# Angles behind the second half of the first norm, a later fetch of the positions, and column sums by pairs of feature runs

## The chip, the cores and the metric

The kernel runs on one NeuronCore of a Trainium2 chip. The metric is device time in microseconds (us), the median of the runs. Engines: PE (TensorE; PEld is its weight load), DVE (VectorE), ACT (ScalarE), POOL (GpSimd) and SP (SyncE). "ACTq" and "SPq" are the engines' own instruction queues where they issue a DMA.

## What is computed

One decoder layer on 512 tokens of width 1024, in float32. Ahead of the first matrix products stands an adaptive norm, and some of the projected heads are rotated by an angle per position:

```python
mod = silu(c) @ w_ada[l] + b_ada[l]                      # six vectors of 1024
shift1, scale1, gate1, shift2, scale2, gate2 = split(mod, 6)
h = rms_norm(x, g_pre_mix[l]) * (1.0 + scale1) + shift1
mix = hybrid_mixer(h, positions, w_in[l], w_out[l])      # q, k rotated by rope(positions)
x = x + gate1 * rms_norm(mix, g_post_mix[l])
...                                                       # then a mixture of 32 experts, top 2
```

`positions` are 512 integers. The angles are positions times 32 (or 64) frequencies, reduced to one turn, and their sine and cosine are the tables `trig[0]` (heads of 64) and `trig[1]` (heads of 128).

## The kernel before, in words

Each engine runs a program of its own, and semaphores join them; nothing is reordered within an engine. The change lies in the first 60 us.

**Loads.** SP issues the constants, four blocks of `x`, then (`first`, L676) two halves of the columns of `w_ada` that give shift1 and scale1. A half is 8 DMAs of 512 KB in four pieces, `FIRST_LANDED`. Behind each half comes half of the weights of the first five projection units (`first_units`, L681 and L682, signal `FIRST_HALVES`). ACT issues small loads, the last of them the positions, spread over 128 partitions (L1278).

**Row norm.** ACT squares the four blocks of x (L1293), takes a root (L1295, `rooted`), DVE inverts it (L1598), ACT scales the blocks into `xn` (L1298), and PE transposes them (L866) into PSUM banks, one for each of the 8 runs k of 128 features.

**First norm.** DVE works out the angles (`reduce_angles(0)`, `finish_angles(0)`, L1594 to L1588), then, half by half, eight steps that add `w_ada` rows times silu(c) into `accA` (`first_sums`, L1551 and L1553, signal `ada_done`). PE sums `accA` over the partitions with one-column matmuls (`sum_first`, L855, signal `modA_done`). DVE adds the bias and makes `gs1`, `sh1` (`first_norm`, L1564 to L1566, signal `gs_ready`). Then the transposed runs are scaled into `hT`: even k by ACT (L1315), odd k by DVE (L1570). `warm` (L862) are matmuls without a use that PE runs between other work: 6 calls before the first column sums and 2 behind them.

**First units.** Five projection units run side by side in banks 0 to 4: four of `qi` (L809) and `kw` (L807), run by run of k. The second column sums stand in PE's program within the fourth run. Next come the `ka` units: unit `ka` 0 uses the bank of `qi` 1, and `ka` 2 that of `ka` 0. Within `ka` 0, `turn_weights_back` (L839) waits for `kw_out`, a copy that ACT makes (L1328) behind the swaps of all four `qi` units.

**Rotation.** For every unit, in order: ACT waits for the unit and copies its halves crosswise (`swap`, L1334, four copies; from the third unit on it waits for POOL to have finished the unit two before). DVE multiplies by the cosine (L1617, signal `rope_ab`, which frees the PSUM bank) once the swap is done. POOL multiplies by the sine and adds (L2111, L2114, signal `roped`). Both DVE and POOL wait for both tables (`trig_ready`), which ACT makes in `sines` (L1284, L1286). Between the rotations DVE adds rows of the next `w_ada` chunk (L1535), and behind `kw` it makes the angles of the second table.

Behind the last scaling of `hT` ACT issues four DMAs for later rows (L1317 to L1320), and only then does it come to the first swap.

Of the kernel before, what the change touches and what calls it, by code (L numbers as in the profile page):

```python
# [21 lines left out]
P = 128  # L22
D = 1024
S = 512
NB = S // P
KD = D // P
# [52 lines left out]
ALU = mybir.AluOpType  # L79
# [89 lines left out]
class Plan:  # L169

    def __init__(self):
        self.bank, self.before, last = {}, {}, {}
        self.tp, self.sc, self.rope, self.unit, self.scores = {}, {}, {}, {}, 0
        self.v = {}

        def use(name, bank, width=1):
            self.bank[name] = bank
            self.before[name] = [last[b] for b in range(bank, bank + width) if b in last]
            for b in range(bank, bank + width):  # L180
                last[b] = name

        def turn(name):
            self.tp[name] = len(self.tp)
            use(name, 2 + self.tp[name] % 2)

        def score(name, counted=True):
            if counted:
                self.sc[name] = len(self.sc)
            use(name, 4 + self.scores % 2)  # L190
            self.scores += 1

        def step(*name):
            self.steps.append(name)

        self.steps = []
        use(("modA",), 6)
        for k in range(KD):
            self.tp[("x", k)] = k
            use(("x", k), (5, 7, 4, 3, 5, 7, 5, 7)[k])  # L200
        units = PROJECTED
        idx_from, att_from, ret_from = units.index(("ka", 1)), units.index(("va", 0)), units.index(("gr", 0))
        for n, (s, b) in enumerate(units):
            name = ("unit", s, b)
            if (s, b) == ("ka", 0):
                use(("kwback",), 7)
            self.unit[name] = n
            use(name, n if (s, b) in FIRST_UNITS_IN else n % 2)
            step(*name)
            if s in TURNED:  # L210
                self.rope[name] = len(self.rope)
            if s in ("vr", "va"):
                self.v[name] = len(self.v)
            for i in range(2 * (n - idx_from), 2 * (n - idx_from) + 2):
                if 0 <= i < len(IHEADS):
                    score(("idx",) + IHEADS[i])
                    step("idx", *IHEADS[i])
            a = 2 * (n - att_from)
            if 0 <= a - 4 < len(AHEADS):
                if (a - 4) % HEADS == 0:  # L220
                    use(("atto", (a - 4) // HEADS), 6)
                step("pv", a - 4)
            for u in (a - 2, a - 1):
                if 0 <= u < len(AHEADS):
                    turn(("pt", u))
                    step("pt", u)
            for u in (a, a + 1):
                if 0 <= u < len(AHEADS):
                    score(("att", u))
                    step("att", u)  # L230
            if ret_from <= n < ret_from + RHEADS:
                self.retention_in(n - ret_from, use)
            if ret_from < n <= ret_from + RHEADS:
                self.retention_out(n - ret_from - 1, use)
            if s == "gr":
                step("gate", b)
            step("sums", s, b)
            if 0 <= a < len(AHEADS):
                step("even", a)
            step("keys", s)  # L240
            if s in ("ka", "va", "kr") and b == NB - 1:
                m = {"ka": 2, "va": 3, "kr": 4}[s]
                if m == 2:
                    use(("MOD", m, 0), 2)
                    use(("MOD", m, 1), 3)
                else:
                    use(("MOD", m, 0), 7)
                    score(("MOD", m, 1), False)
                step("MOD", m)
        self.retention_out(RHEADS - 1, use)  # L250
        step("RETN")
        step("OUT")
        for b in range(NB):
            turn(("rett", b))
        for b in range(NB):
            use(("wout", b), (4, 6, 0, 4)[b], 2)
        use(("MOD", 5, 0), 0)
        use(("MOD", 5, 1), 1)
        for b in range(NB):
            turn(("h2", b, 0))  # L260
            turn(("h2", b, 1))
        for b in range(NB):
            use(("router", b), 6 + b % 2)
        use(("rank",), 5)
        use(("early",), 4)
        use(("table",), 7)
# [12 lines left out]
def build(nc, t, out):  # L279
# [3 lines left out]
    with ExitStack() as ctx:  # L283
# [191 lines left out]
        def prow(ap, n):  # L475
            return ap.broadcast_to([P, n])
# [3 lines left out]
        def bank(use):  # L480
            return ps[plan.bank[use]]

        def read_out(use):
# [12 lines left out]
            if kind == "unit":  # L496
                return g_ready, use[2] + 1
            return {"modA": lambda: (gs_ready, 4),
                    "router": lambda: (lg_ready, use[1] + 1),
                    "MOD": lambda: (mod_ready, 2 * (use[1] - 2) + use[2] + 1),  # L500
                    "idx": lambda: (relu_ready, IHEADS.index(use[1:]) + 1),
# [7 lines left out]
        def take(pe, use):  # L509
            for earlier in plan.before[use]:  # L510
                pe.wait_ge(*read_out(earlier))
            return ps[plan.bank[use]]
# [287 lines left out]
        def _(pe):  # L800
# [48 lines left out]
            def sum_first(half):  # L849

                pe.wait_ge(ada_done, half + 1)
                o = bank(("modA",))
                for m in range(2):
                    for k in range(half * FIRST_K, (half + 1) * FIRST_K):
                        mm = pe.matmul(o[:, m * KD + k:m * KD + k + 1], accA[:, m, k * P:(k + 1) * P], ones[:, 0:1],  # L855
                                       start=True, stop=True)
                mm.then_inc(modA_done, 1)

            def warm(n):

# [411 lines left out]
        def _(act):  # L1272
# [2 lines left out]
            act.dma_start(raw_rows[0:KD, :], t["g_pre_mix"].rearrange("l (k p) -> (l k) p", p=P)).then_inc(pre_in, 16)  # L1275
            act.dma_start(raw_rows[KD:3 * KD, :],
                          t["b_ada"].rearrange("l (k p) -> (l k) p", p=P)[0:2 * KD, :]).then_inc(pre_in, 16)
            act.dma_start(posi, prow(t["positions"], S)).then_inc(pos_in, 16)  # L1278
            act.wait_ge(c_in, 16)
            a.activation(ctmp[:, 0:8], cc, ACT.Exp, scale=-1.0).then_inc(c_exp, 1)  # L1280

# [9 lines left out]
            for b in range(NB):  # L1291
                act.wait_ge(rows_in[b], 16)
                a.activation(xn[:, b, :], x3[:, b, :], ACT.Square, accum_out=ss1[:, b:b + 1]).then_inc(x_ss, 1)  # L1293
            act.wait_ge(x_ss, NB)
            a.activation(r1, ss1, ACT.Sqrt, bias=eps, scale=1.0 / D).then_inc(rooted, 1)  # L1295
            act.wait_ge(x_r, 1)
            for b in range(NB):
                a.activation(xn[:, b, :], x3[:, b, :], ACT.Identity, bias=zero, scale=ss1[:, b:b + 1]).then_inc(x_n, 1)  # L1298
            sines(0)

            def bring(use, dst):

                act.wait_ge(tp_done, plan.tp[use] + 1)
# [4 lines left out]
                a.activation(dst, src, ACT.Copy).then_inc(evac, 1)  # L1308

            for half in range(2):
                act.wait_ge(gs_ready, 2 * half + 2)
                for k in range(half * FIRST_K, (half + 1) * FIRST_K, 2):
                    act.wait_ge(tp_done, k + 1)
                    a.activation(hT3[:, k, :], bank(("x", k))[:, :], ACT.Identity, bias=sh1[:, k:k + 1],  # L1315
                                 scale=gs1[:, k:k + 1]).then_inc(x_evA, 1)
            act.dma_start(G1, prow(t["g_post_mix"], D)).then_inc(post_in, 16)  # L1317
            act.dma_start(S2, prow(t["g_pre_ffn"], D)).then_inc(post_in, 16)
            act.dma_start(rb[:, 0:NG], prow(t["b_group"], NG)).then_inc(post_in, 16)
# [183 lines left out]
        def _(dve):  # L1503
# [52 lines left out]
                        link(ins)  # L1556
                ins.then_inc(ada_done, 1)

            def first_norm(half):

                at = slice(half * FIRST_K, (half + 1) * FIRST_K)
                o = bank(("modA",))
                dve.wait_ge(modA_done, half + 2)
                v.tensor_tensor(sh1[:, at], o[:, 0:KD][:, at], cb[:, 0:KD][:, at], ALU.add).then_inc(gs_ready, 1)  # L1564
                link(v.tensor_tensor(modA_s[:, at], o[:, KD:2 * KD][:, at], cb[:, KD:2 * KD][:, at], ALU.add))
                relay(v.scalar_tensor_tensor(out=gs1[:, at], in0=modA_s[:, at], scalar=1.0, in1=cg[:, at], op0=ALU.add,  # L1566
                                             op1=ALU.mult), gs_ready, 2 * half + 2)
                for k in range(half * FIRST_K + 1, (half + 1) * FIRST_K, 2):
                    dve.wait_ge(tp_done, k + 1)
                    v.tensor_scalar(hT3[:, k, :], bank(("x", k))[:, :], gs1[:, k:k + 1], sh1[:, k:k + 1], ALU.mult,  # L1570
                                    ALU.add).then_inc(x_evV, 1)

            def reduce_angles(n):

# [15 lines left out]
            dve.wait_ge(modA_done, 1)  # L1590
            link(v.tensor_copy(cgb, bank(("modA",))[:, 16:40]))
            dve.wait_ge(cst_in, 16)
            dve.wait_ge(pos_in, 16)
            link(v.tensor_copy(posf, posi))  # L1594
            reduce_angles(0)
            finish_angles(0)
            dve.wait_ge(rooted, 1)
            v.reciprocal(ss1, r1).then_inc(x_r, 1)  # L1598
            for half in range(2):
                first_sums(half)  # L1600
                first_norm(half)

            def rotate(s):

# [621 lines left out]
```

## Time and profile before

| what | us |
|---|---|
| median of 3 runs | 667.65 |
| lowest and highest | 667.1, 668.76 |
| the profiled execution | 668.33 |
| its span in the trace | 666.4 |
| busy: PE, DVE, ACT, POOL | 626.2, 375.0, 206.1, 101.8 |

The profiled execution is 1.9 us longer than its span, and 0.7 us longer than the median. The page's chain is followed back from the last instruction: at each step to what released it, or to the instruction before it on its engine.

### The profile page before, as it was taken

The numbers are of one execution on the slowest core, as the hardware profiler recorded it, in microseconds if no ns is written. First come the engines' busy times: TensorE is split into PE (matmuls) and PEld (weight loads), VectorE is DVE, ScalarE is ACT, GpSimd is POOL, SyncE is SP. The second block draws the span as 40 slices with busy tenths as digits, with TensorE's granted clock in tenths as the row PEclk, the third lists the DMA queues.
The fourth block names the chain that finished last, engine by engine and source line by source line (L and its number), as shares of the span: only waits on it lengthen the run. The fifth ranks groups of instructions, "written<-read, shape, count | busy, mean of one in ns | idle before, by whom it ended". The sixth has DMA issues, their size and how long they took to land.

```text
span 666.4 us, 7075 instructions
## 1 busy us (share of the span) xinstructions
PE 626.2 (94%) x2391; PEld 294.7 (44%) x2391; DVE 375.0 (56%) x710; ACT 206.1 (31%) x410; POOL 101.8 (15%) x96
## 2 busy tenths in 40 slices
PE   3899999999999999999999999899999999979992
PEld 2664444343444444455644465434344443423330
DVE  3857968999886773246861459833233242322056
ACT  4506434434244545421121251113122121211023
POOL 1006533300233221000000001111211212110001
PEclk9799999999999999999999998999999999998997
DMA  9996552513407053060298656999999999999997
GB/s 310 382 382 221 216 177 75 183 70 99 155 0 253 1 195 122 18 243 31 98 385 338 232 190 228 329 383 421 418 423 418 420 420 420 417 419 413 408 411 160
DMA packets 51701, 174.70 MB, mean 262 GB/s; under 512 B 9528, under 2 KB 9680, under 8 KB 40784
## 3 DMA queue, kind: packets, MB, share of 16 engines
q1 hardware_dynamic: 44448, 160.26, 62.0%
q0 software_dynamic: 6160, 12.10, 5.7%
q10 hardware_dynamic: 1056, 1.87, 0.8%
q8 instruction: 20, 0.33, 0.2%
q14 instruction: 17, 0.14, 0.1%
HBM read 168.43 MB, written 15.21 MB: 276 GB/s over the span
## 4 chain that ended last, share of the span: by engine, by line
PE 74%; DVE 13%; DMA 5%; issue 4%; ACT 2%; SPq 1%; ACTq 0%; DVEq 0%; POOLq 0%
PE psum L809 17%; PE psum L1131 15%; PE psum L1192 9%; PE psum L810 8%; PE psum L993 8%; DVE score L1632 2%; DMA ring<-in_w_down_exp 2%; PE psum L1104 2%; DVE sm L1631 2%; DVE score L1862 2%; DVE rows L1535 2%; PE psum L950 2%; PE psum L970 2%; PE psum L958 1%; PE psum L933 1%
## 5 line engine op out<-in xcount | busy, mean ns | idle before, releaser
L809 PE MATMUL psum<-hT,ring 128*128 128x512 f32 (+1 forms) x320 | 136.4, 578 | 0.5 <-ACT hT L1315 0.5
L1131 PE MATMUL psum<-ring,hT 128*64 128x512 f32 (+2 forms) x320 | 92.2, 594 | 2.0 <-DMA ring<-in_w_up_exp 1.7
L809 PEld LDWEIGHTS psum<-hT,ring 128*128 128x128 f32 x320 | 59.9, 191 | 69.9 <-issue 61.6
L810 PE MATMUL psum<-ring,hT 128*128 128x512 f32 x192 | 85.2, 597 | 0.0
L1983 DVE TENSOR_SCALAR work<-work 128x256 f32<-128x256 f32 x16 | 4.6, 291 | 101.8 <-PE psum L1141 76.0
L1334 ACT ACTIVATE both_bufs<-psum 32x512 f32<-32x512 f32 (+2 forms) x68 | 38.4, 564 | 61.6 <-PE psum L809 58.1
L1535 DVE SCALAR_TENSOR_TENSOR rows<-ring,sm,rows 128x512 f32<-128x512 f32 x64 | 56.1, 876 | 1.7
L810 PEld LDWEIGHTS psum<-ring,hT 128*128 128x128 f32 x192 | 35.6, 190 | 44.6 <-issue 44.2
L1131 PEld LDWEIGHTS psum<-ring,hT 128*64 128x64 f32 (+2 forms) x320 | 31.7, 142 | 49.0 <-issue 46.3
L1433 ACT ACTIVATE work<-psum 128x256 f32<-128x256 f32 x17 | 6.5, 384 | 146.9 <-PE psum L1131 146.9
L1192 PE MATMUL psum<-ring,work 128*64 128x512 f32 (+1 forms) x160 | 40.1, 598 | 0.7 <-ACT work L1439 0.7
L2158 POOL DMA_INDIRECT pair_rows<-work,pid_t x16 | 16.0, 1001 | 152.8 <-DVE work L1995 152.8
L1131 PE MATMUL psum<-both_bufs,hT 128*64 128x512 f32 x64 | 31.1, 644 | 3.4 <-issue 3.4
L1131 PE MATMUL psum<-xs,hT 128*64 128x512 f32 x64 | 31.2, 644 | 0.0
L1995 DVE TENSOR_SCALAR work<-psum,sinT 128x512 f32<-128x512 f32 x17 | 12.8, 751 | 29.8 <-PE psum L1192 25.3
L2111 POOL TENSOR_TENSOR both_bufs<-both_bufs 128x512 f32<-128x512 f32 (+1 forms) x13 | 17.2, 1320 | 80.7 <-ACT both_bufs L1334 80.7
L1985 DVE RECIPROCAL work<-work 128x256 f32<-128x256 f32 x16 | 28.1, 1753 | 0.5
L1131 PE MATMUL psum<-rows,hT 128*64 128x512 f32 x64 | 28.2, 593 | 0.0
L993 PE MATMUL psum<-ring,work 128*128 128x512 f32 x64 | 28.0, 592 | 0.0
L993 PE MATMUL psum<-ring,hT 128*128 128x512 f32 x64 | 28.0, 592 | 0.0
L1631 DVE MAX8 sm<-score 128x8 f32<-128x256 f32 (+2 forms) x48 | 26.7, 556 | 1.2
L1877 DVE CUSTOM_DVE_ANT_0 xs<-psum,score 128x256 f32<-128x256 f32 (+2 forms) x24 | 12.4, 554 | 24.9 <-PE psum L950 24.8
(322 smaller groups left out, 900.7 us busy)
## 6 DMA issues: line engine op xcount, KB each, us to landing
ring<-in_w_down_exp SPq DMA_DIRECT2D x20, 1024.0 KB, 18.5
ring<-in_w_ada SPq DMA_DIRECT2D x8, 2048.0 KB, 13.6
ring<-in_w_in SPq DMA_DIRECT2D x7, 2048.0 KB, 8.8
ring<-in_w_gate_exp SPq DMA_DIRECT2D x14, 1024.0 KB, 20.0
ring<-in_w_up_exp SPq DMA_DIRECT2D x14, 1024.0 KB, 22.9
ring<-in_w_ada SPq DMA_DIRECT2D x16, 512.0 KB, 10.6
ring<-in_w_gate_exp SPq DMA_DIRECT2D x12, 512.0 KB, 15.4
ring<-in_w_up_exp SPq DMA_DIRECT2D x12, 512.0 KB, 15.7
```

The costliest lines, as they stand in the source:

```text
L809: return pe.matmul(o[:, at], w[:, k, b * P:(b + 1) * P], hT3[:, k, at], **ends)
L810: return pe.matmul(o[:, :], hT3[:, k, b * P:(b + 1) * P], w[:, k, :], **ends)
L950: pe.matmul(o[:, 0:n], qaT[lo:lo + DH, h // 2, b * P:(b + 1) * P], kaT[lo:lo + DH, h // 2, 0:n], start=True, stop=True).then_inc(sc_done, 1)
L993: mm = pe.matmul(o[:, :], mixed, w[:, k, n * 512:(n + 1) * 512], start=(half == 0 and k == 0), stop=(half == 1 and k == KD // 2 - 1))
L1131: mm = pe.matmul(o[rows, :], XT[u % 2][:, k, rows], both(GU_SLOT[place])[:, k, :, :], start=(k == 0), stop=(k == KD - 1))
L1192: mm = pe.matmul(o[rows, :], HT[u % 2][:, i, rows], down_of(DOWN_SLOT[place])[:, i, n * 512:(n + 1) * 512], start=(i == 0), stop=(i == KF ...
L1334: ins = a.activation(SWAPPED[r % 2][here, at], bank(s)[there, at], ACT.Copy)
L1535: ins = v.scalar_tensor_tensor(out=acc, in0=w[:, k, :], scalar=sc_[:, k:k + 1], in1=acc, op0=ALU.mult, op1=ALU.add)
L1631: link(v.max(top8, m))
L1985: v.reciprocal(e, e).then_inc(gu_step, 1)
L2111: g.tensor_tensor(other, other, trig[table][:, 1, at], ALU.mult).then_inc(crossed, 1)
L2158: g.indirect_dma_start(out=y_dram, out_offset=bass.IndirectOffsetOnAxis(ap=pid_t[:, u:u + 1], axis=0), in_=YO[u % 2], in_offset=None, boun ...
```

## The change

- DVE: the reciprocal (L1598) and both halves of the first sums stand first; the copy of the positions, `reduce_angles(0)` and `finish_angles(0)` stand behind the last scaling of the first norm.
- ACT: the DMA of the positions is issued behind the four squares; `sines(0)` stands behind the last scaling into `hT`, ahead of the four DMAs and of the first swap.
- PE: the column sums of a half are made in two pairs of runs. Of the first half, each pair signals for itself, and the second pair goes to a bank of its own (bank 2, where unit `qi` 2 then waits for `gs_ready` 2). In the second half there is one signal, as before.
- DVE and ACT take the first norm pair by pair: three small instructions (L1564 to L1566) and one scaling for each of the four pairs.

```diff
@@ Plan
         use(("modA",), 6)
+        use(("modB",), 2)
@@ read_out
+                    "modB": lambda: (gs_ready, 2),
@@ PE, sum_first(half)
-                o = bank(("modA",))
-                for m in range(2):
-                    for k in range(half * FIRST_K, (half + 1) * FIRST_K):
-                        mm = pe.matmul(o[:, m * KD + k:m * KD + k + 1], accA[:, m, k * P:(k + 1) * P], ones[:, 0:1],
-                                       start=True, stop=True)
-                mm.then_inc(modA_done, 1)
+                for pair in range(2 * half, 2 * half + 2):
+                    o = take(pe, ("modB",)) if pair == 1 else bank(("modA",))
+                    for k in range(2 * pair, 2 * pair + 2):
+                        for m in range(2):
+                            mm = pe.matmul(o[:, m * KD + k:m * KD + k + 1], accA[:, m, k * P:(k + 1) * P], ones[:, 0:1],
+                                           start=True, stop=True)
+                    if pair != 2:
+                        mm.then_inc(modA_done, 1)
@@ ACT
-            act.dma_start(posi, prow(t["positions"], S)).then_inc(pos_in, 16)
             act.wait_ge(c_in, 16)
...
                 a.activation(xn[:, b, :], x3[:, b, :], ACT.Square, accum_out=ss1[:, b:b + 1]).then_inc(x_ss, 1)
+            act.dma_start(posi, prow(t["positions"], S)).then_inc(pos_in, 16)
...
-            sines(0)
...
-            for half in range(2):
-                act.wait_ge(gs_ready, 2 * half + 2)
-                for k in range(half * FIRST_K, (half + 1) * FIRST_K, 2):
-                    act.wait_ge(tp_done, k + 1)
-                    a.activation(hT3[:, k, :], bank(("x", k))[:, :], ACT.Identity, bias=sh1[:, k:k + 1],
-                                 scale=gs1[:, k:k + 1]).then_inc(x_evA, 1)
+            for k in range(0, KD, 2):
+                act.wait_ge(gs_ready, k // 2 + 1)
+                act.wait_ge(tp_done, k + 1)
+                a.activation(hT3[:, k, :], bank(("x", k))[:, :], ACT.Identity, bias=sh1[:, k:k + 1],
+                             scale=gs1[:, k:k + 1]).then_inc(x_evA, 1)
+            sines(0)
@@ DVE
-            def first_norm(half):
-                at = slice(half * FIRST_K, (half + 1) * FIRST_K)
+            def first_norm(pair):
+                at = slice(2 * pair, 2 * pair + 2)
+                o = bank(("modB",) if pair == 1 else ("modA",))
+                dve.wait_ge(modA_done, min(pair + 2, 4))
...
+                k = 2 * pair + 1
+                dve.wait_ge(tp_done, k + 1)
...
+            dve.wait_ge(rooted, 1)
+            v.reciprocal(ss1, r1).then_inc(x_r, 1)
+            for half in range(2):
+                first_sums(half)
+                for pair in range(2 * half, 2 * half + 2):
+                    first_norm(pair)
             dve.wait_ge(pos_in, 16)
             link(v.tensor_copy(posf, posi))
             reduce_angles(0)
             finish_angles(0)
-            dve.wait_ge(rooted, 1)
-            v.reciprocal(ss1, r1).then_inc(x_r, 1)
-            for half in range(2):
-                first_sums(half)
-                first_norm(half)
```

## Rows read from the trace of the kernel before

**Rows 1.** The chain in order of time, 0 to 80 us: start, us, what.

```profile
26.36 1.82 PE psum L855 x16
...
29.59 2.82 PE psum L809 x8
...
42.31 1.68 PE psum L855 x16
...
62.59 0.34 PE psum L839 x4
...
75.77 4.49 PE psum L809 x10
```

**Rows 2.** DVE's timeline, 0 to 45 us: start, us, instruction, idle before and releaser.

```profile
10.49 0.43 DVE L1594 CAST rows<-both_bufs 128x512 f32<-128x512 int32 x1 [4.15 <-DMA both_bufs<-in_positions]
...
16.19 0.72 DVE L1551 TENSOR_SCALAR work<-ring,sm 128x1024 f32<-128x1024 f32 x1
16.95 9.21 DVE L1553 SCALAR_TENSOR_TENSOR work<-ring,sm,work 128x1024 f32<-128x1024 f32 x7
...
30.89 9.21 DVE L1553 SCALAR_TENSOR_TENSOR work<-ring,sm,work 128x1024 f32<-128x1024 f32 x7
```

**Rows 3.** Line L676, its issue at 10.4 us: the first half's last DMA.

```profile
L676 SPq DMA_DIRECT2D ring<-in_w_ada x1: 1226/1226/1226, 10.4 to 10.4; - x1
...
DMA to landing us min/median/max: 11.3/11.3/11.3
```

**Rows 4.** Line L682, its issue at 12.8 us: the first units' weights, first half.

```profile
L682 SPq DMA_DIRECT2D both_bufs<-in_w_in x1: 2451/2451/2451, 12.8 to 12.8; - x1
...
DMA to landing us min/median/max: 12.2/12.2/12.2
```

**Rows 5.** ACT's timeline, 0 to 75 us, columns as in rows 2.

```profile
12.06 0.30 ACT L1295 ACTIVATE sm<-sm,cst 128x4 f32<-128x4 f32 x1
...
22.27 0.81 ACT L1284 ACTIVATE both_bufs<-both_bufs,cst 128x512 f32<-128x512 f32 x1
22.99 0.61 ACT L1286 ACTIVATE both_bufs<-both_bufs 128x512 f32<-128x512 f32 x1
...
46.72 0.35 ACTq L1317 DMA_DIRECT2D rows<-in_g_post_mix  x1
...
48.07 0.45 ACTq L1320 DMA_DIRECT2D rb<-in_b_expert  x1
51.67 3.95 ACT L1334 ACTIVATE both_bufs<-psum 32x384 f32<-32x384 f32 x8 [4.17 <-PE psum L809]
...
61.07 0.59 ACT L1328 ACTIVATE both_bufs<-psum 8x512 f32<-8x512 f32 x1
```

**Rows 6.** ACT's timeline, 130 to 140 us: a table load and what follows it.

```profile
133.14 1.28 ACT L1363 ACT_TABLE_LOAD   x1
138.23 0.40 ACT L1363 ACTIVATE xs<-xs,sm 128x128 f32<-128x128 f32 x1 [3.81 <-DVE sm L1877]
```

**Rows 7.** DVE's timeline, 40 to 76 us.

```profile
47.15 0.81 DVE L1570 TENSOR_SCALAR hT<-psum,sm 128x512 f32<-128x512 f32 x1 [1.86 <-PE psum L866]
53.66 0.56 DVE L1617 TENSOR_TENSOR work<-psum,both_bufs 128x384 f32<-128x384 f32 x1 [5.70 <-ACT both_bufs L1334]
...
74.88 0.69 DVE L1617 TENSOR_TENSOR work<-psum,both_bufs 128x512 f32<-128x512 f32 x1
```

**Rows 8.** PE's timeline, 0 to 60 us: the two warming calls behind the column sums.

```profile
28.02 1.11 PE L862 MATMUL psum<-cst 128*128 128x256 f32 x4
```

```profile
13.20:17.60 4.40, 0.01 (x1) 0.00 (x0) 4.23 (x8) 1.29 (x2) 0.00 (x0) 1.00 1.05 387
18.50:25.30 6.80, 6.52 (x20) 5.03 (x21) 6.62 (x6) 5.07 (x6) 0.00 (x0) 0.50 1.07 374
...
164.00:165.30 1.30, 0.04 (x1) 0.00 (x0) 1.23 (x5) 0.00 (x0) 0.00 (x0) 0.99 1.02 337
165.30:168.70 3.40, 3.36 (x4) 1.51 (x5) 2.56 (x9) 1.76 (x6) 0.00 (x0) 0.50 1.06 390
```

More of the change, by code:

```diff
@@ L1557, in first_sums @@
                 ins.then_inc(ada_done, 1)
-            def first_norm(half):
-                at = slice(half * FIRST_K, (half + 1) * FIRST_K)
-                o = bank(("modA",))
-                dve.wait_ge(modA_done, half + 2)
-                v.tensor_tensor(sh1[:, at], o[:, 0:KD][:, at], cb[:, 0:KD][:, at], ALU.add).then_inc(gs_ready, 1)
+            def first_norm(pair):
+                at = slice(2 * pair, 2 * pair + 2)
+                o = bank(("modB",) if pair == 1 else ("modA",))
+                dve.wait_ge(modA_done, min(pair + 2, 4))
+                v.tensor_tensor(sh1[:, at], o[:, 0:KD][:, at], cb[:, 0:KD][:, at], ALU.add)
                 link(v.tensor_tensor(modA_s[:, at], o[:, KD:2 * KD][:, at], cb[:, KD:2 * KD][:, at], ALU.add))
                 relay(v.scalar_tensor_tensor(out=gs1[:, at], in0=modA_s[:, at], scalar=1.0, in1=cg[:, at], op0=ALU.add,
[L1567 to L1571, printed above, removed]
+                                             op1=ALU.mult), gs_ready, pair + 1)
+                k = 2 * pair + 1
+                dve.wait_ge(tp_done, k + 1)
+                v.tensor_scalar(hT3[:, k, :], bank(("x", k))[:, :], gs1[:, k:k + 1], sh1[:, k:k + 1], ALU.mult,
+                                ALU.add).then_inc(x_evV, 1)
             def reduce_angles(n):
```

## The prediction, made before the changed kernel ran

> **What bounds the kernel now.** I read first the chain of waits in order of time, because the edit touches only the first 60 us: what counts is which wait ends last there, and whether the engines behind it have slack. [Rows 1, 2] It waits for the positions, on which DVE's cast at 10.49 us depends, runs through the angles and the first sums on DVE, reaches the column sums on PE at 26.36, and from 29.59 on it is PE without a break until past 80 us. So the head is bound by DVE and the loads, and what follows by PE. I call the start of the first units U; before, U = 29.59.
>
> Next the timelines of DVE and ACT. [Rows 2] DVE comes to its sums at 16.19: the angles hold it for 5.70 us. The sums follow without a wait, 0.76 us for the first step and 9.21 / 7 = 1.32 for each of the other seven, to 26.16. [Rows 7] DVE has scaled run 7 at 47.96 and then stands idle for 5.70 us until ACT's first swap is done: a hole as long as the angles. [Rows 5] ACT also has a hole, from the issue of its last DMA (48.52) to the first swap at 51.67: only 3.15 us. Last I read the landings and the granted clock.
>
> **Part 1: angles off the front of the sums.** [Rows 5] The root is done at 12.36, so DVE may begin at about 12.4 in place of 16.19, 3.8 us sooner. It doesn't gain so much, since the loads come next. [Rows 3] The last DMA of the first half is issued at 10.4 and lands 11.3 later, at 21.7. Steps 0 to 5 take 0.76 + 5 x 1.32 = 7.4 us and are done by about then even if they wait a little for their own pieces; steps 6 and 7 need 2.6 more: 21.75 + 2.6 = 24.4. The gain is 26.16 - 24.4 = **1.8 us**. The bounds: 3.8 if the pieces came sooner, and under 1.8 by what the positions delay them. Their 256 KB move from before these pieces to between them, so I count the bytes ahead of 21.7 as the same and take 0. In the transposes ACT and PE also gain 3 us or so, but nobody waited for them: six warming calls lay between them and the sums.
>
> **Part 2: pairs.** [Rows 1] The 16 passes of the column sums took 1.82 us, 0.91 a pair. Before, units began 1.41 us behind the last pass, for the small instructions and a scaling. Now the first pair is done at 24.5 + 0.9 = 25.4 and run 0 is scaled 1.3 us later, at 26.7. But PE has its second pair (to 26.35) and two warming calls, 1.11 us [rows 8], ahead of the units: U = 27.45. So the pairs give only what takes the scaling out of the way: 29.59 - 27.45 = 2.15, of which 1.8 is part 1 and **0.35** the pairs. Unit `qi` 2 waits for the second pair's small instructions: the first pair's scaling to 26.8 (0.81 us, [rows 7]) and 0.5 more, 27.3, before PE gets there. [Rows 4] The units' weights land at 12.8 + 12.2 = 25.0, 2.4 us before U: no wait. [Rows 1, 2] The second column sums stand at 42.31 - 29.59 = 12.7 behind U, now at 40.2; DVE's second sums are done by 40.1 even if they gain nothing. Three further small instructions of some 0.16 us on DVE lie beside PE's work. So far the change gives 2.15 us.
>
> **Part 3: where the angles go.** Everything behind U moves with it. [Rows 7] Run 7 is scaled by 47.96 - 29.59 = 18.4 behind U, at 45.8. Then DVE needs 5.7 for the angles: 51.55. [Rows 6] ACT's table load costs nothing: such a load is seen to run ahead of its wait (133.14, and the activation follows 3.81 idle us behind it); it would be 1.28 if it didn't. [Rows 5] The sine's successor starts 0.72 behind it: 52.27. The four DMA issues started together with the activation before them and took 48.52 - 46.72 = 1.80: 54.07. Only then comes the first swap, which stood at 51.67. ACT, DVE and POOL begin the rotations **2.4 us later** than before, while PE is 2.15 us sooner. The two holes of 5.7 and 3.15 us don't line up: the angles fill DVE's, and sines and DMA issues come on top of that for ACT.
>
> **Who waits for it.** PE does, twice. [Rows 5] The copy for `kw_out` ended at 61.66, behind four swaps that are paced by POOL; now 64.05. [Rows 1] PE wanted it at 62.59, 0.93 later than it was ready, and now wants it at 60.44: a wait of 3.6 us in all, part of it already at `ka` 0, whose bank the swap of `qi` 1 holds. PE is then 1.5 later than before. [Rows 7] The rotation of `ka` 0 is done on DVE at 75.57, at the end of a stretch in which DVE works back to back from 53.66; now at 77.96. [Rows 1] PE took that bank at 75.77, only 0.2 behind it. So PE is held there until 2.4 - 0.2 = **2.2 us later than before**. From there on the chain is PE's again, and I see no load that is bound to the clock on the wall: the loads follow freed slots. The 2.2 stay to the end.
>
> **Part 4: the clock.** [Rows 9] PE was idle from 13.2 to 17.6, and from 18.5 to 25.3 the granted clock was 0.5, the 1.2 GHz level; it was back when the column sums began, as warming matmuls had run until then. [Rows 5, 8] Now the transposes end some 4 us sooner, as the root is inverted at 12.4 and not 16.2, by about 18. Six warming calls, of 1.11 / 2 = 0.56 us each, or twice that at the lower clock, end at 21 to 24.5, and PE idles until 24.5: up to 3.5 us. A gap of 1.3 us was enough in one place: 164.0 to 165.3, then 0.5 for 3.4 us [rows 9]. A fall now meets the column sums and the units. Bounds: 0, if it falls and ends in the gap; 3.4, half of 6.8 us. I take the shorter stretch, 3.4 / 2 = **1.7**: the new gap is smaller than the one of 4.4 that brought 6.8 us. The waits of part 3, 1.0 and 2.6 us, can bring a second fall: 1.7 less the 0.65 by which PE is early at `ka` 2 (77.3 against 77.96), so 1.05, up to 2.75.
>
> The Trainium skill says (TensorE: Matmul & The Clock Gate, "What's actually happening") that the throttled clock is the default and that activity releases it; after a pause PE begins slowly. That speaks against this change, as it takes DVE's wait out from behind the warming matmuls. By that rule the time is the forecast's or the two falls' below, and without it that of rival 1. The trace agrees: 0.50 behind both gaps [rows 9].
>
> **The sum** against the profiled execution (668.33, span 666.4): -1.8 - 0.35 + 3.6 + 0.7 (the further wait at `ka` 2, rounded) = +2.2, and +1.7 for one fall: 672.2. The median lies 0.7 lower, so 667.65 + 3.9 = **671.5 us**.
>
> **Rivals.**
> 1. No fall that costs anything: +2.2, 669.9 us. For it: the fall may lie in the gap. Against it: all the gaps above brought one.
> 2. Two falls: 671.5 + 1.05 to 2.75, so 672.6 to 674.3. For it: a wait of 2.6 us is twice the 1.3 that was enough.
> 3. Not slower: the rotations aren't late. The place is ACT between the scaling of run 6 and the first swap. If sines and DMA issues came to run before the swap's due time, PE would keep its 2.15: 665.5 us. It decides where the first swap starts no later than the 0.93 us slack of `kw_out` allows, U + 22.1 + 0.9 = 50.5. Against it: DVE alone is busy until 51.55. It needs the angles to be shorter than 2.2 us, or U to move far less than they.
> 4. The head gains nothing and half of the late chain is absorbed: within 0.3% of before, about 668. For it: ACT's swaps wait for POOL anyway.
>
> **How the numbers follow.** One fall 0.35, two falls 0.25, no fall 0.20, rival 3 0.12, rival 4 0.08. A measurement of this kernel can tell about 0.3% (2.0 us) from no change. Of "no fall" (669.9 against the bound 669.65) 0.08 is within; rival 3 at 665.5 lies at the other bound, and I give 0.08 of it to faster and 0.04 to same. So faster 0.08, same 0.20, slower 0.72. The range leaves out rival 3 and the worst of the two falls: 667.5 to 674.5.
>
> **What would show it.** Sums' end (`ada_done`) on DVE at 24.4 and not 22.4; U at 27.5 at full clock; the first swap at about U + 26.6, with ACT idle before the sine and the DMA issues between; PE idle for 1 us at `ka` 0 and for some 2.6 us at L839; DVE's rotation of `ka` 0 done about 50.5 us behind U (46.0 before); granted clock 0.5 somewhere in 22 to 32. The prediction is wrong if L839 has no wait before it, if ACT's DMA issues lie before the sines, or if PE catches up between 78 and 100 us.

## The result, and the profile after

The changed kernel takes 673.13 us (median of 5, from 671.05 to 677.68; before 667.65, also of 5, from 667.1 to 670.13). The ratio is 1.0086, 95% interval 1.0063 to 1.0109: **slower by 5.7 us**. The profiled execution took 674.95 us with a span of 673.1, 6.7 more than before. Line numbers behind the changed places are 2 to 4 higher; L811 is the old L809, L858 the old L855, L841 the old L839.

The chain in order of time, 0 to 110 us, of the changed kernel, to be laid beside [rows 1]:

```profile
9.20 12.31 DMA ring<-in_w_ada
...
24.27 3.58 PE psum L858 x16
...
29.75 4.31 PE psum L811 x8
...
43.97 1.68 PE psum L858 x16
...
67.33 0.56 PE psum L841 x4
67.88 13.61 PE psum L811 x28
...
82.13 7.06 PE psum L811 x16
```

The column sums begin at 24.27, 2.1 us sooner than before. But units begin at 29.75 (29.59 before), the second column sums at 43.97 (42.31), L841 at 67.33 (62.59), and `ka` 2 at 82.13 (75.77). So the chain is 0.16, 1.66, 4.74 and 6.36 us late at these points: the whole loss has come about by 82 us, in three steps.

Behind that point the two executions also differ where the change has no part in it. PE's timeline at a short pause, first before, then changed, and the stretch behind it in the changed kernel:

```profile
165.34 2.07 PE L908 MATMUL psum<-rows,cst 128*128 128x512 f32 x2 [1.29 <-DVE sm L1877]
171.67 1.12 PE L912 MATMUL psum<-rows,cst 128*128 128x512 f32 x2 [1.28 <-DVE sm L1880]
171.60:175.00 3.40, 3.33 (x8) 1.63 (x9) 2.56 (x11) 1.76 (x6) 0.00 (x0) 1.00 1.04 387
```

In the kernel before, this pause was followed by 3.4 us at half the clock [rows 9]; in the changed kernel it was not, nor in any of the eleven runs below, whose PE idles for 1.27 to 1.30 us at the same place. So the lag shrinks from 6.33 us to 4.80 by 414 us (409.24 before), and grows again to 6.7, with 6.8 us of low clock from 415.4 on where the kernel before has 3.4. That 6.36 at 82 us and 6.7 at the end lie so close is chance.

**The front.** DVE's timeline, the lines that answer to [rows 2]:

```profile
12.45 0.75 DVE L1553 TENSOR_SCALAR work<-ring,sm 128x1024 f32<-128x1024 f32 x1 [0.95 <-DMA ring<-in_w_ada]
...
16.09 2.60 DVE L1555 SCALAR_TENSOR_TENSOR work<-ring,sm,work 128x1024 f32<-128x1024 f32 x2 [1.57 <-DMA ring<-in_w_ada]
18.89 5.32 DVE L1555 SCALAR_TENSOR_TENSOR work<-ring,sm,work 128x1024 f32<-128x1024 f32 x4 [0.20 <-DMA ring<-in_w_ada]
```

The sums are now held by the loads, three times, and end at 24.2.

**The clock.** Stretches of the changed kernel, columns as in [rows 9]:

```profile
19.50:24.20 4.70, 0.00 (x0) 0.00 (x0) 4.52 (x4) 0.00 (x0) 0.00 (x0) 0.86 1.08 373
24.30:33.00 8.70, 8.70 (x26) 6.83 (x27) 6.14 (x12) 1.55 (x2) 0.00 (x0) 0.50 1.05 387
64.95:67.30 2.35, 0.00 (x0) 0.01 (x1) 2.28 (x4) 2.17 (x5) 1.06 (x2) 0.99 1.04 344
67.30:70.60 3.30, 3.27 (x8) 1.73 (x9) 3.23 (x4) 1.97 (x4) 2.66 (x2) 0.50 1.03 391
```

The first pause on PE's timeline:

```profile
16.73 2.75 PE L866 MATMUL psum<-cst 128*128 128x256 f32 x12
24.27 3.58 PE L858 MATMUL psum<-cst,work 128*128 128x1 f32 x16 [4.79 <-DVE work L1555]
```

The six warming calls end at 19.5. PE is idle for 4.8 us, and the clock falls at 22.9, inside the pause. Then PE works for 8.7 us at half the clock: the column sums take 3.58 us (1.82 before), the first eight passes of the units 4.31 (2.82). Behind the second pause of 2.35 us it works 3.3 us at half the clock again, and the 28 passes of L811 take 13.61 us (12.21). The mean granted clock of the two profiled executions is nearly the same, 0.977 before and 0.976 in the changed kernel: what differs is the work that stands in the low stretches. Before, the first of them held transposes and warming calls.

**The rotations.** ACT's timeline, 40 to 75 us, to be laid beside [rows 5]:

```profile
55.34 0.81 ACT L1287 ACTIVATE both_bufs<-both_bufs,cst 128x512 f32<-128x512 f32 x1 [4.82 <-DVE both_bufs L1590]
55.34 0.35 ACTq L1319 DMA_DIRECT2D rows<-in_g_post_mix  x1
...
56.05 0.61 ACT L1289 ACTIVATE both_bufs<-both_bufs 128x512 f32<-128x512 f32 x1
...
56.69 0.45 ACTq L1322 DMA_DIRECT2D rb<-in_b_expert  x1
57.19 3.95 ACT L1336 ACTIVATE both_bufs<-psum 32x384 f32<-32x384 f32 x8 [0.52 <-issue]
```

DVE's timeline, the scaling of run 7, the cast, the first rotation:

```profile
48.89 0.81 DVE L1572 TENSOR_SCALAR hT<-psum,sm 128x512 f32<-128x512 f32 x1 [1.61 <-PE psum L870]
49.62 0.42 DVE L1602 CAST rows<-both_bufs 128x512 f32<-128x512 int32 x1
...
59.19 0.56 DVE L1620 TENSOR_TENSOR work<-psum,both_bufs 128x384 f32<-128x384 f32 x1 [3.88 <-ACT both_bufs L1336]
```

And PE's timeline:

```profile
62.99 1.95 PE L811 MATMUL psum<-hT,ring 128*128 128x512 f32 x4 [0.46 <-DVE work L1620]
67.33 0.56 PE L841 MATMUL psum<-cst,both_bufs 8*128 8x8 f32 x4 [2.38 <-ACT both_bufs L1330]
```

From the start of run 7's scaling to the first swap it is 57.19 - 48.89 = 8.30 us, where it was 51.67 - 47.15 = 4.52 [rows 5, 7]. PE pays with waits of 0.46 and 2.38 us.

### The profile page after: what moved, and what is told of

Its sections match the earlier page's. It is cut to its first block, busy times and chain, and to the rows that moved or that the text cites. A ratio compares the mean times of both kernels' runs of the same rounds, so it can differ in the third digit from the quotient of the medians.

```text
span 673.1 us, 7085 instructions
## 1 busy us (share of the span) xinstructions
PE 628.6 (93%) x2391; PEld 297.5 (44%) x2391; DVE 375.7 (56%) x716; ACT 206.4 (31%) x410; POOL 101.7 (15%) x96
## 4 chain that ended last, share of the span: by engine, by line
PE 67%; DVE 13%; SPq 7%; DMA 5%; issue 4%; ACT 2%; POOL 1%; ACTq 0%; DVEq 0%; POOLq 0%
PE psum L811 15%; PE psum L1135 12%; PE psum L812 8%; PE psum L997 8%; PE psum L1196 7%; SPq L573 4%; DVE score L1635 2%; DMA ring<-in_w_down_exp 2%; DVE sm L1634 2%; DVE score L1865 2%; PE psum L1108 2%; DMA ring<-in_w_ada 2%; DVE rows L1537 2%; PE psum L974 2%; PE psum L954 2%
## 5 line engine op out<-in xcount | busy, mean ns | idle before, releaser
L811 PE MATMUL psum<-hT,ring 128*128 128x512 f32 (+1 forms) x320 | 138.8, 587 | 0.5 <-DVE work L1620 0.5
L1135 PE MATMUL psum<-ring,hT 128*64 128x512 f32 (+2 forms) x320 | 93.9, 618 | 3.2 <-DMA ring<-in_w_up_exp 2.8
L811 PEld LDWEIGHTS psum<-hT,ring 128*128 128x128 f32 x320 | 61.0, 195 | 70.8 <-issue 63.4
L1986 DVE TENSOR_SCALAR work<-work 128x256 f32<-128x256 f32 x16 | 4.6, 290 | 99.0 <-PE psum L1145 73.2
L1135 PE MATMUL psum<-both_bufs,hT 128*64 128x512 f32 x64 | 28.2, 593 | 3.5 <-issue 3.5
L1998 DVE TENSOR_SCALAR work<-psum,sinT 128x512 f32<-128x512 f32 x17 | 12.8, 750 | 30.1 <-PE psum L1196 25.6
L1135 PE MATMUL psum<-xs,hT 128*64 128x512 f32 x64 | 28.2, 594 | 0.0
L1880 DVE CUSTOM_DVE_ANT_0 xs<-psum,score 128x256 f32<-128x256 f32 (+2 forms) x24 | 12.4, 554 | 24.9 <-PE psum L954 24.8
## 6 DMA issues: line engine op xcount, KB each, us to landing
ring<-in_w_ada SPq DMA_DIRECT2D x16, 512.0 KB, 10.4
```

The lines of the kernel that those rows point to most:

```text
L811: return pe.matmul(o[:, at], w[:, k, b * P:(b + 1) * P], hT3[:, k, at], **ends)
L1135: mm = pe.matmul(o[rows, :], XT[u % 2][:, k, rows], both(GU_SLOT[place])[:, k, :, :], start=(k == 0), stop=(k == KD - 1))
```

## The experiments

I had one theory with two prices: the rotations come late, and PE's pauses bring the lower clock. Its rivals were that one of the two alone does it. All ratios are to the kernel before. A measure inside a trace is the start of `ka` 2 on PE's timeline: 75.70 before, 82.06 in the changed kernel. It tells of the head alone. What the whole span gained or lost against before differs from it by -1.7 to +3.1 us over these traces, so the ratios, from 6 to 12 executions each, are read beside it.

**Warming up to the column sums.**

```diff
             warm(6)
+            for j, n in ((2, 4), (3, 6)):
+                pe.wait_ge(FIRST_LANDED[j], 16 * (KD // PIECES))
+                warm(n)
             sum_first(0)
```

> The changed kernel with ten more warming calls on PE ahead of the first column sums, four behind the landing of the third piece of the first half and six behind that of the fourth, so that PE isn't idle before 24.3 us. Theory (late rotations and a lower clock, each with a price of its own): the granted clock stays at 1 through the column sums and first units, the sums take 1.8 and not 3.6 us, the units begin at 27.5 and not 29.75, and the second column sums at 40.2 and not 43.97; the waits of PE at the first ka unit and at L841's transposes stay, 0.5 to 1 and 2.4 to 2.6 us. So 3.8 us less than the changed kernel: ratio to before 1.003, 669.3 us. Rival 1 (only the late rotations count, PE has time until then): no gain, 673, 1.008. Rival 2 (only the clock counts): 1.000 or less.

Measured: 1.0033 (1.0008 to 1.0059). PE's timeline:

```profile
24.22 1.95 PE L858 MATMUL psum<-cst,work 128*128 128x1 f32 x16
...
26.97 2.74 PE L811 MATMUL psum<-hT,ring 128*128 128x384 f32 x8
...
39.45 1.84 PE L858 MATMUL psum<-cst,work 128*128 128x1 f32 x16
...
62.95 0.38 PE L841 MATMUL psum<-cst,both_bufs 8*128 8x8 f32 x4 [2.37 <-ACT both_bufs L1333]
63.27 12.28 PE L811 MATMUL psum<-hT,ring 128*128 128x512 f32 x28
...
76.79 5.42 PE L811 MATMUL psum<-hT,ring 128*128 128x512 f32 x12 [0.61 <-DVE work L1623]
```

Stretch behind the wait at L841:

```profile
63.00:66.40 3.40, 3.40 (x12) 1.71 (x13) 3.33 (x4) 2.13 (x4) 2.61 (x2) 1.00 1.06 396
```

The sums take 1.95 us, units begin at 26.97, the second column sums 4.35 us sooner than in the changed kernel. Both rivals fall: the time drops by more than half, and not to that of before, though the interval leaves the second rival's 1.000 only narrowly. The wait of 2.37 us at L841 is there, but in this execution no lower clock follows it (28 passes in 12.28 us). It is the fastest of the twelve (667.84 us, mean clock 0.985). Four of the others took 671.7 to 674.3 us with a mean clock of 0.978 to 0.981, so they had low stretches that this one lacks; where, isn't shown. Instead PE waits for DVE at `ka` 2, 0.61 us, as the prediction had it for the case without a second fall.

**The clock alone, in the kernel before.**

```diff
-            warm(6)
             sum_first(0)
```

> The kernel before without the six warming calls ahead of the first column sums. Nothing else changes. It prices the clock alone: PE idles for 4 us (22.1 to 26.2) before column sums that begin when they began. Theory: the granted clock is 0.5 through the sums and the first units, the sums take up to 3.6 us in place of 1.8, the first run's units 1.5 more: the second column sums 2 to 4 us later, ratio 1.003 to 1.006. Rival (the lower clock in the changed kernel has another cause): 1.000.

Measured: 1.0035 (1.0018 to 1.0051), +2.3 us. Stretches, then PE's timeline:

```profile
22.20:26.20 4.00, 0.00 (x0) 0.00 (x0) 3.85 (x3) 1.38 (x3) 0.00 (x0) 0.50 1.08 365
26.20:33.00 6.80, 6.79 (x23) 5.77 (x24) 3.07 (x7) 1.45 (x2) 0.00 (x0) 0.50 1.05 387
```

```profile
26.21 3.57 PE L855 MATMUL psum<-cst,work 128*128 128x1 f32 x16 [4.10 <-DVE work L1552]
...
31.49 3.54 PE L809 MATMUL psum<-hT,ring 128*128 128x384 f32 x8
...
44.77 1.84 PE L855 MATMUL psum<-cst,work 128*128 128x1 f32 x16
```

With nothing moved, matmuls without a use are worth 2.3 us. Here the clock doesn't fall in the pause of 4.1 us: it fell at 16.0, in the pause ahead of the transposes, and stayed at 0.50 until 33.1, 17.1 us in place of 6.8. The warming calls had brought it back before the sums. The second column sums are 2.6 us late. This settles the clock as a cause with a price of its own.

**The angles behind the second sums, in one piece.** DVE idled 6.63 us there. (The lines at the old places are taken out; the cut below doesn't show that.)

```diff
                 first_sums(half)
+                if half == 1:
+                    dve.wait_ge(pos_in, 16)
+                    link(v.tensor_copy(posf, posi))
+                    reduce_angles(0)
+                    finish_angles(0)
@@ ACT
+                if k == FIRST_K:
+                    sines(0)
```

> The changed kernel with the angles on DVE behind the second half's sums, where DVE stood idle for 6.63 us (39.05 to 45.68), and both sines on ACT ahead of the scaling of run 4. The first sums keep their early start, and warming is as in the changed kernel. Theory: the low clock in the head stays (second column sums at about 44, against 42.3 before), but the first swap begins as soon as its unit is done, at about 53.4, PE waits neither at the first ka unit nor at the head-weight transposes, and the second fall of the clock goes with them: 1.7 us over before, up to 2.3 if run 4 comes late; ratio 1.0025 to 1.0035, about 669.5 us. Rival (the late rotations cost little, the low clock does it all): 1.007 to 1.009.

Measured: 1.0008 (0.9988 to 1.0027), less than the 1.0025 to 1.0035 expected. PE has no wait at the first `ka` unit or at L841, and `ka` 2 begins at 75.89. A stretch of the head, PE's `ka` 2 and ACT's first swap:

```profile
24.30:31.10 6.80, 6.80 (x21) 5.28 (x21) 5.24 (x11) 2.84 (x3) 0.00 (x0) 0.50 1.05 386
...
75.89 6.28 PE L811 MATMUL psum<-hT,ring 128*128 128x512 f32 x14
...
51.86 3.94 ACT L1337 ACTIVATE both_bufs<-psum 32x384 f32<-32x384 f32 x8 [4.12 <-PE psum L811]
```

It waits for its unit again, as before. So with the lower clock still in the head (0.50 from 24.3 to 31.1 us), having the rotations on time takes nearly all the loss away. I had expected the second column sums at 44 us; they stood at 42.3, as the loads came 0.5 us sooner in this execution and the low stretch was 6.8 and not 10.2 us.

**The positions in front of everything.** (Here too the lines at the old places are taken out.)

```diff
+            act.dma_start(posi, prow(t["positions"], S)).then_inc(pos_in, 16)
             act.dma_start(cc, t["c"].rearrange("a (p k) -> (a p) k", k=KD)).then_inc(c_in, 16)
@@ DVE
+            dve.wait_ge(cst_in, 16)
+            dve.wait_ge(pos_in, 16)
+            link(v.tensor_copy(posf, posi))
+            reduce_angles(0)
+            finish_angles(0)
             dve.wait_ge(modA_done, 1)
@@ ACT
                 a.activation(xn[:, b, :], x3[:, b, :], ACT.Identity, bias=zero, scale=ss1[:, b:b + 1]).then_inc(x_n, 1)
+            sines(0)
```

> Pairs and the early start of the sums as in the changed kernel, but the positions are the first DMA that ACT issues, DVE works the angles out at 5 to 11 us while it waits for the root, and the sines stand behind the scaling into xn as before. Theory: sums start at 12.4 and end at 24.3 as in the changed kernel; PE is idle before the column sums and its clock falls: units at 29.6; no wait from the rotations. So before plus 1.7 us: 1.0025, 669.3. Rival 1 (the clock's fall costs nothing once the rotations are on time): 665.5, 0.997. Rival 2 (positions in front delay x and the pieces, the sums end later than 24.8): 1.004 or more.

> As the run with the positions in front, with the ten more warming calls behind the landings of the last two pieces. Theory: both costs are gone, and only the gain of the head is left: units at 27.5 against 29.59, 2.1 us less than before: 665.5, ratio 0.9968. Rival (the head's gain is lost further down in any case): 0.999 to 1.001.

Measured: 0.9993 (0.9970 to 1.0015) without and 0.9995 (0.9977 to 1.0013) with ten more warming calls. Rotations are on time in both. The first expectation missed by 0.3%: its profiled execution (671.4 us) does show what I expected, the clock at 0.50 from 26.2 to 33.0 us and `ka` 2 at 76.97, but the median is 667.6, so most executions must have paid less than this one. The record of the twelve bears that out as far as it goes: the profiled one had a mean clock of 0.978, the nine that took 668.5 us or less 0.982 to 0.986. That their low stretches were shorter in the head, and not elsewhere, is not shown. The second expectation missed, and PE's timeline of that run says why:

```profile
19.42 7.07 PE L866 MATMUL psum<-cst 128*128 128x256 f32 x32
26.33 1.84 PE L858 MATMUL psum<-cst,work 128*128 128x1 f32 x16
```

The vector c landed behind the positions, its exponential ran at 7.24 us, and x was squared and transposed some 3 us later; then sixteen warming calls kept PE until 26.3, although the sums were ready by 24.5. I had taken the count over from the changed kernel, whose transposes end at 16.9 us and not at 19.6. With four more calls in place of ten:

```diff
-            for j, n in ((2, 4), (3, 6)):
+            for j, n in ((3, 4),):
```

> As the run with the positions in front, with four more warming calls behind the landing of the last piece in place of ten, as ten ran until 26.3 where the sums were ready at 24.3. Theory: column sums at 24.4 at full clock, units at 27.1, ka 2 at 73.2 against 75.0 with ten and 77.0 with none; 0.9965. Rival (warming has no part in it): as the run with none.

Measured: 0.9966 (0.9937 to 0.9995). The profiled execution is one of the slower of its twelve (670.9 against a median of 666.4) and shows a fall at 28.0 us for 3.4 us, though PE had no pause just ahead of it but 0.61 us in front of the sums, and `ka` 2 at 75.28, so the expected start of 73.2 isn't shown by it.

**The angles split, and warming.** DVE does the cast and five steps behind the second sums and four steps where the change has all; warming as in the first run, and not in the cut below. `finish_angles` now takes a range of its steps.

```diff
                 first_sums(half)
+                if half == 1:
+                    dve.wait_ge(pos_in, 16)
+                    link(v.tensor_copy(posf, posi))
+                    reduce_angles(0)
+                    finish_angles(0, slice(0, 1))
...
-            dve.wait_ge(pos_in, 16)
-            link(v.tensor_copy(posf, posi))
-            reduce_angles(0)
-            finish_angles(0)
+            finish_angles(0, slice(1, 4))
```

> The changed kernel with the ten more warming calls of the first run, and with the angles split: the cast and the first five steps on DVE behind the second half's sums (38.0 to 41.3 us), the other four (2.3 us) where the change has all of them. Theory: units at 27.0 and the clock held, as in the first run; the first swap at 49.4, when its unit is done (49.2), in place of 52.84; no wait of PE at the first ka unit and at the head-weight transposes. The whole gain of the head stays: ka 2 begins at 73.2 to 73.5 against 75.7 before, ratio 0.9962 to 0.997. Rival (something further down takes it back): ka 2 at 73.4 too, but ratio 0.999 to 1.001.

Measured: 0.9972 (0.9952 to 0.9993), **faster than before**, by a margin as small as 0.07% at the near end of the interval. Against the first run this takes away only the late rotations: `ka` 2 at 73.86 against 76.79, and 1.0033 becomes 0.9972. Of the 2.93 us, 0.28 were there when the units began (26.69 against 26.97). The profiled execution doesn't show the gain at its end: its span is 666.4 us, that of before, although PE was still 3.4 us ahead at 425 us. Where that went is not shown. The gain rests on the twelve executions. PE, then ACT:

```profile
26.69 2.74 PE L811 MATMUL psum<-hT,ring 128*128 128x384 f32 x8
...
60.02 0.38 PE L841 MATMUL psum<-cst,both_bufs 8*128 8x8 f32 x4 [0.27 <-ACT both_bufs L1333]
...
73.86 7.13 PE L811 MATMUL psum<-hT,ring 128*128 128x512 f32 x16 [0.61 <-DVE work L1628]
```

```profile
48.20 0.61 ACT L1292 ACTIVATE both_bufs<-both_bufs 128x512 f32<-128x512 f32 x1
48.35 1.01 ACTq L1324 DMA_DIRECT2D rb<-in_b_group  x1
49.39 0.46 ACTq L1325 DMA_DIRECT2D rb<-in_b_expert  x1
49.89 2.46 ACT L1339 ACTIVATE both_bufs<-psum 32x384 f32<-32x384 f32 x5 [1.08 <-PE psum L811]
```

A rest of the waits is left, 0.27 and 0.61 us. The view lays the 1.08 us ahead of the swap at PE's door, but the unit had been done for about a microsecond: ACT's queue was issuing DMAs until 49.85.

**The DMA issues ahead of the sines**, once in that kernel and once in the changed one:

```diff
-            sines(0)
             act.dma_start(G1, prow(t["g_post_mix"], D)).then_inc(post_in, 16)
...
             act.dma_start(rb[:, NG:NG + NE], prow(t["b_expert"], NE)).then_inc(post_in, 16)
+            sines(0)
```

> The kernel with split angles and warming, and ACT's four DMAs for later rows issued ahead of the sines, where ACT stood idle, in place of behind them. There the first swap began at 49.89, though its unit was done at about 48.8, as the issues lasted until 49.85. Theory: swap at 48.9, no wait of 0.27 us at the head-weight transposes, and ka 2 at 73.0 to 73.3 in place of 73.86: 0.6 to 0.9 us less, ratio 0.996. Rival (DVE's own work holds ka 2 in any case): ka 2 stays at 73.8.

> The changed kernel with ACT's four DMAs issued ahead of the sines. ACT stood idle there, and the issues ended 0.5 us behind the cosine (57.14 against 56.66). Theory: the first swap 0.5 us sooner, counted from the last scaling of run 7 (7.8 in place of 8.3 us), the rest as in the changed kernel, 672.6, 1.0075 to 1.008; the second fall of the clock comes in some executions and not in others. Rival (the DMA issues are the whole of the late swaps): 1.004 or less.

Measured: 0.9977 (0.9955 to 0.9999) and 1.0069 (1.0051 to 1.0088). In the traces both did as expected. In the first, the swap starts at 49.12 and `ka` 2 begins without a wait, 0.7 us sooner:

```profile
73.15 7.13 PE L811 MATMUL psum<-hT,ring 128*128 128x512 f32 x16
```

In the second, the swap is 56.42 - 48.61 = 7.8 us behind the scaling of run 7 (8.3 in the changed kernel). So the issues are 0.5 us of the late swaps and no more. A difference of 0.7 us is too small for the clocked runs: 0.9972 and 0.9977 can't be told apart.

**The pairs.** Alone in the kernel before (positions, angles and sines all stand at their old places), and taken out of the kernel with split angles (column sums and scalings by halves again). The main lines of both:

```diff
@@ alone, against the changed kernel
+            dve.wait_ge(pos_in, 16)
+            link(v.tensor_copy(posf, posi))
+            reduce_angles(0)
+            finish_angles(0)
             dve.wait_ge(rooted, 1)
             v.reciprocal(ss1, r1).then_inc(x_r, 1)
@@ taken out, against the split kernel
-                for pair in range(2 * half, 2 * half + 2):
-                    first_norm(pair)
+                first_norm(half)
```

> The kernel before with the pairs alone: positions, angles and sines stand where they stood. Theory: first sums from 16.2 to 26.2, the clock is back by the column sums as warming runs until then, units 0.4 us earlier than before (29.2 against 29.59), rotations on time: 0.9993, 667.2. Rival (pairs make PE wait for unit qi 2 or DVE late): 1.001 or more.

> As the split angles with warming, but the column sums and the first norm by halves, as before the change; everything else the same. It sizes the pairs. Theory: units begin 0.4 to 0.5 us later than with pairs (27.5 against 27.0), and everything behind follows by that. Rival: pairs cost as much in further waits as they give, no difference in the start of ka 2.

Measured: alone 0.9986 (0.9962 to 1.0009); without them 0.9971 (0.9951 to 0.9992), against 0.9972 with. The traces do show them: from the first column sum to the units it is 2.75 us with pairs (25.98 to 28.73 alone in the old kernel; 23.94 to 26.69 in the split one), and 3.37 without, in the kernel with halves:

```profile
23.61 1.95 PE L855 MATMUL psum<-cst,work 128*128 128x1 f32 x16
...
26.98 4.49 PE L809 MATMUL psum<-hT,ring 128*128 128x384 f32 x8 [0.45 <-ACT hT L1315]
```

So the pairs are worth 0.6 us at the start of the units where the clock is full, and the times can't confirm it; they show no cost either. The start of `ka` 2 doesn't price them: in this execution of the kernel with halves the clock fell at 27.0, for 3.4 us, behind the pause of 0.45 us. The first eight passes took 4.49 us in place of 2.74, and `ka` 2 began at 75.13, 1.27 later than with pairs. The kernel before had a pause of the same length there and no fall.

## Why the prediction was right or wrong

The direction was right for the reasons given, and 673.1 lies in the range. But the likeliest case, 671.5 us with one costly fall, wasn't the one that came in the profiled execution: that was rival 2, with two falls. That the measured time lies in its span of 672.6 to 674.3 is partly luck, as one term was 2.1 us too small and others too large.

- **Front of the sums: right.** Not 3.8 us but what the loads leave: 24.2 against the 24.4 predicted, with DVE waiting three times for pieces.
- **Pairs: right in place, a little small.** 0.35 predicted with warming behind them, 0.6 measured.
- **Late rotations: right in mechanism, 0.7 us too large.** Predicted, from the start of run 7's scaling, 54.07 - 45.0 = 9.1 us; measured 8.30. The table load cost nothing, as I had it: it ran at 49.23, while ACT waited for the angles. I let the four DMA issues start with the cosine. They started with the sine, one activation earlier (55.34). So the waits of PE were 0.46 + 2.38 = 2.8 us and not 3.6. Undoing just this (first run against split angles) moved `ka` 2 by 2.93 us.
- **First fall: the mis-sized term, and the step that failed.** I had the pause at up to 3.5 us and so smaller than the one of 4.4. It was 4.79. I had counted the later fetch of the positions as worth nothing, but x landed sooner with it: its last square began at 9.2 to 9.7 us in the seven traces with the late fetch, and at 10.9 to 11.4 in the three with the positions issued last of the small loads at 2.1 us. So the root was inverted at 11.33 and not 12.4, the transposes ended at 16.9 and not 18, and six warming calls took 2.75 us and not the 3.3 or more I had. I took 1.7 us with 3.4 as the upper bound. The second column sums stood at 43.97 against 40.2 predicted for full clock: 3.8 us. I had counted half of a low stretch of 3.4 or 6.8 us; in the trace it lasted 10.2 (22.9 to 33.1), and it met the column sums, as I wrote, but I gave them no term: they alone took 1.8 us more. The ten extra warming calls gave back 4.35 us in the trace and 0.5% in time.
- **Second fall: right in size, perhaps held too unlikely.** In the trace 1.4 (28 passes of L811) and 0.2 (L841), so 1.6 where I had 1.7. Net of DVE's rotation of `ka` 0, which ended at 81.08 and would have held PE until then in any case, it is about 1.0, against 1.05 predicted. It came in two of three profiled executions with this pause, in the changed kernel and with the DMAs ahead of the sines; with warming the same pause of 2.37 us brought none. In what share of executions it comes isn't settled.
- **The evidence for falls was thinner than I took it.** I called the 1.3 us at 164 us enough for a fall, and held against rival 1 that all the gaps brought one. The same gap brought none in twelve other traces.
- **No absorption between 78 and 100 us: right.** That the lag stays to the end isn't: it was 6.36 us at 82, 4.80 at 414 and 6.7 at the end, as other falls came and went.
- The account: 3.8 - 2.15 = 1.7 at the second column sums (1.66 measured), + 2.84 waits + 0.24 beside them = 4.74 at L841, + 1.62 second fall = 6.36.

The Trainium skill (TensorE: Matmul & The Clock Gate, "HAM oscillation — how this bites in real kernels") describes matmul bursts that start at the throttled clock because of the wait in front of them, so that the wait costs more than its own length. The changed kernel's trace agrees: behind a pause of 4.79 us the column sums took 3.58 us in place of 1.82.

## What to carry to other kernels

Moving work off the front of a chain moves the gap as well: ask what PE does while it waits at the new place, and size the warming work to the new wait: behind the landings of the last pieces ten calls fitted in one kernel, and in another, whose transposes ended 2.7 us later, four fitted and ten held the sums up. A hole on one engine isn't room for a step that runs through two: angles filled DVE's hole of 5.7 us exactly, and the sines and DMA issues behind them then overran ACT's hole of 3.15. Three parts that each look free can be tried one by one; here the good one (earlier sums) beats the kernel before, by 0.3%, only with warming added and with angles and sines where they don't delay the swaps, split or in front of everything. And a profile is one execution: behind the change its time moved by up to 3 us from trace to trace, and low-clock stretches came and went, so a gain at 75 us of the trace is to be confirmed by many executions.

## What the hardware did that I had not expected

- The lower clock lasted while PE was busy: 8.7 of 8.7 us at 0.50 in the changed kernel, and 6.79 of 6.80 in the kernel before without warming, in both cases with the one-column sums in front. Those sums took 1.95 us at full clock and 3.57 at half.
- A pause of the same length (2.38 and 2.37 us) was followed by a fall in one execution and by none in another; one of 1.3 us by a fall in one of thirteen.
- The low stretches of the head lasted 3.4, 6.8, 10.2 and 17.1 us in different runs.
- DMA issues on ACT's queue run beside an activation in flight: 55.34 and 55.34 in the changed kernel. One of them took 1.01 us in place of 0.45 (rb, in the split kernel).
- The small load of c, issued at 1.19 us behind the positions in place of 0.74 ahead of them, let its exponential run at 7.24 us and not at 3.44.
